# The experts' first biases loaded in their turned layout by four transfers from ScalarE's queue, in place of 16 transposes on TensorE and an eviction

## The edit

The 16 transposes on PE, their wait, the bank, the eviction on DVE and PE's later wait for it are gone, and so is SP's load of `bgu`. In their place ACT issues four transfers right behind `z_evac(1)`, one for each block q of 512 biases. Each writes 128 partitions x 32 experts x 4 values straight into the turned layout. Its longest run in memory is four floats, 16 bytes, so a transfer has 4096 runs and the four have 16384. In `bias_gu` the order of the 16 values of an expert is now block by block (q, c) instead of (pair, c, half), so `add_bias` reads its bias with a view of one dimension more. DVE waits for the four transfers before the first expert's tokens.

```
-            sp.dma_start(bgu, b_gate_up[0]).then_inc(small_in, 16)
...
-            pe.wait_ge(small_in, SMALL)
-            for pair in range(2):
-                for c in range(4):
-                    for half in range(2):
-                        a = pair * FF + half * BLK + c
-                        j = (pair * 8 + c * 2 + half) * EXPERTS
-                        tr = pe.transpose(B[7][:, j:j + EXPERTS], bgu[:, a:a + BLK - c:4], ident[0:EXPERTS, 0:EXPERTS])
-            tr.then_inc(bgu_ps, 1)
             z_unit(2)
...
             z_evac(1)
+            for q in range(4):
+                act.dma_start(bias_gu[:, :, q, :], b_gate_up[0][:, q * BLK:(q + 1) * BLK].rearrange("e (p c) -> p e c", c=4))\
+                    .then_inc(bgu_in, 16)
             z_evac(2)
...
-            dve.wait_ge(bgu_ps, 1)
-            dve.tensor_copy(bias_gu[:, :, :], B[7][:, :].rearrange("p (j e) -> p e j", e=EXPERTS)).then_inc(bgu_ok, 1)
...
-                    dve.tensor_tensor(gub[:, pair, :].rearrange("p (j s) -> p j s", s=SLOTS),
-                                      GU[pair][:, :].rearrange("p (j s) -> p j s", s=SLOTS),
-                                      bias_gu[:, bass.ds(e, 1), 8 * pair:8 * pair + 8].rearrange("p a j -> p (a j)")
-                                      .unsqueeze(2).to_broadcast([P, 8, SLOTS]), ALU.add).then_inc(bias_ok, 1)
+                    dve.tensor_tensor(gub[:, pair, :].rearrange("p (c h s) -> p c h s", c=4, h=2),
+                                      GU[pair][:, :].rearrange("p (c h s) -> p c h s", c=4, h=2),
+                                      bias_gu[:, bass.ds(e, 1), 2 * pair:2 * pair + 2, :].rearrange("p a h c -> p (a h) c")
+                                      .rearrange("p h c -> p c h").unsqueeze(3).to_broadcast([P, 4, 2, SLOTS]),
+                                      ALU.add).then_inc(bias_ok, 1)
...
             dve.wait_ge(bd_in, 32)
+            dve.wait_ge(bgu_in, 64)
             tokens_in(0)
```

More of the change, by code:

```diff
@@ L100, in build @@
         gain = sb("gain", [P, D])
-        bias_gu = sb("bias_gu", [P, EXPERTS, 16])
+        bias_gu = sb("bias_gu", [P, EXPERTS, 4, 4])
         raw = sb("raw", [P, RING, UNIT])
@@ L154, in build @@
         stage = fb("stage", [P, TT, D])
-        bgu = stage[0:EXPERTS, :, :].rearrange("p t n -> p (t n)")
         qmT = stage[0:QK, :, :].rearrange("p t n -> p (t n)").rearrange("p (h t) -> p h t", h=HEADS)
@@ L210, in build @@
         small_in = sem("small_in")
-        SMALL = 16 * 6
+        SMALL = 16 * 5
         bd_in = sem("bd_in")
@@ L230, in build @@
         nsin_ok = sem("nsin_ok")
-        bgu_ps = sem("bgu_ps")
-        bgu_ok = sem("bgu_ok")
+        bgu_in = sem("bgu_in")
         z_ps = sem("z_ps")
@@ L611, in _ @@
             gate_block()
-            pe.wait_ge(bgu_ok, 1)
             landed_front(pe, U_UP)
```

## The program it belongs to

```
h = rms_norm(x);  z = h @ w_in                      # 3688 columns, split among the heads and gates
x = x + (sigmoid(g_a) * (A @ w_a) + sigmoid(g_b) * (B @ w_b)) @ w_out
t = rms_norm(x)
for each expert e and the tokens that chose it:
    gu  = t @ w_gate_up[e] + b_gate_up[e]           # 2048 values: 1024 gate, 1024 linear
    glu = min(gu[:1024], 7);  lin = clip(gu[1024:], -7, 7)
    act = glu * sigmoid(1.702 * glu) * (lin + 1)
    y   = act @ w_down[e] + b_down[e]
x = x + gated sum of y;  out = rms_norm(x)
```

## Where the time went without the edit

| | |
|---|---|
| median of three runs | 1183.23 us (1181.96 to 1184.37) |
| profiled execution, its own time | 1181.82 us |
| span of its trace | 1180.0 us (1.82 us lie around it) |
| PE busy | 1102.3 us, 93% |
| DVE, ACT, POOL busy | 279.0, 164.0, 10.2 us |
| DMA | 431.22 MB, 365 GB/s over the span |

### Profiler output for the unedited kernel

The page is one execution under the profiler, slowest core; times in us unless marked ns, Lnnn a source line. Parts: engine busy times, 40 slices in busy tenths (PEclk is TensorE's granted clock), DMA queues, the critical chain, the costliest instruction groups (busy, mean ns, idle before and its releaser), DMA issues.

```text
span 1180.0 us, 13249 instructions
## 1 busy us (share of the span) xinstructions
PE 1102.3 (93%) x5094; PEld 473.9 (40%) x5094; DVE 279.0 (24%) x662; ACT 164.0 (14%) x341; POOL 10.2 (1%) x28
## 2 busy tenths in 40 slices
PE   7999999999999999999999999999999999999996
PEld 5578887633333333333333333333333333333332
DVE  2056432321111211111111111111111111111113
ACT  2144440210001000000000000000000000000002
POOL 0101000000000000000000000000000000000000
PEclk9999999999999999999999999999999999999998
DMA  9823313469999999999999999999999999999993
GB/s 307 315 75 147 136 72 126 160 288 405 429 429 430 427 427 430 429 428 427 429 429 429 427 427 430 429 428 427 429 429 430 427 427 430 429 428 427 429 429 158
DMA packets 43265, 431.22 MB, mean 365 GB/s; under 512 B 5808, under 2 KB 7984, under 8 KB 18640
## 3 DMA queue, kind: packets, MB, share of 16 engines
q1 hardware_dynamic: 42960, 430.46, 87.2%
q10 hardware_dynamic: 288, 0.52, 0.1%
HBM read 429.92 MB, written 1.05 MB: 365 GB/s over the span
## 4 chain that ended last, share of the span: by engine, by line
DMA 57%; PE 41%; DVE 1%; issue 1%; ACT 1%; SPq 0%; DVEq 0%; ACTq 0%
DMA raw<-in_w_gate_up 56%; PE bank L835 15%; PE bank L493 8%; PE bank L526 4%; PE bank L851 4%; PE bank L718 2%; PE bank L497 2%; PE bank L535 1%; PE bank L672 1%; PE bank L770 1%; PE bank L803 1%; DMA x_res<-in_x 1%; PE bank L736 0%; PE bank L813 0%; DVE x_res L1457 0%
## 5 line engine op out<-in xcount | busy, mean ns | idle before, releaser
L835 PE MATMUL bank<-raw,xT 128*64 128x512 f32 x2048 | 465.2, 598 | 56.0 <-DMA raw<-in_w_gate_up 54.4
L835 PEld LDWEIGHTS bank<-raw,xT 128*64 128x64 f32 x2048 | 137.9, 136 | 357.7 <-issue 230.7
L851 PE MATMUL bank<-raw,actT 128*64 128x512 f32 x1024 | 233.2, 597 | 0.0
L1408 DVE COPY ev_gu<-bank 128x512 f32<-128x512 f32 x32 | 22.1, 692 | 532.7 <-PE bank L835 532.7
L851 PEld LDWEIGHTS bank<-raw,actT 128*64 128x64 f32 x1024 | 71.7, 137 | 132.5 <-issue 126.7
L1401 DVE TENSOR_TENSOR gub<-bank,bias_gu 128x512 f32<-128x512 f32 x64 | 43.9, 686 | 169.5 <-PE bank L497 169.5
L1065 ACT COPY ev_gu<-bank 128x512 f32<-128x512 f32 x32 | 18.8, 586 | 413.3 <-PE bank L835 413.3
L803 PE MATMUL bank<-ev_dn,scat 64*128 64x512 f32 x256 | 64.3, 621 | 1.2 <-ACT ev_dn L1075 0.8
L770 PE MATMUL bank<-x_res,onehot 128*64 128x512 f32 x264 | 62.3, 592 | 0.0
L493 PE MATMUL bank<-hT,raw 128*128 128x256 f32 x256 | 58.9, 383 | 0.0
L493 PEld LDWEIGHTS bank<-hT,raw 128*128 128x128 f32 x256 | 47.5, 190 | 8.4 <-issue 2.5
(11 more groups left out here) (234 smaller groups left out, 594.1 us busy)
## 6 DMA issues: line engine op xcount, KB each, us to landing
raw<-in_w_gate_up SPq DMA_DIRECT2D x128, 2048.0 KB, 25.4
raw<-in_w_down SPq DMA_DIRECT2D x64, 2048.0 KB, 24.9
raw<-in_w_in SPq DMA_DIRECT2D x6, 2048.0 KB, 14.5
raw<-in_w_out SPq DMA_DIRECT2D x2, 2048.0 KB, 9.7
raw<-in_w_branch_mla SPq DMA_DIRECT2D x1, 2048.0 KB, 9.0
raw<-in_w_branch_dsa SPq DMA_DIRECT2D x1, 2048.0 KB, 7.8
raw<-in_w_in SPq DMA_DIRECT2D x1, 1664.0 KB, 16.8
x_res<-in_x SPq DMA_DIRECT2D x2, 512.0 KB, 4.9
```

Source lines behind the costliest of these rows:

```text
L835: mm = pe.matmul(GU[pair][half * SLOTS:(half + 1) * SLOTS, :], xT[:, c, b, :], w[:, at:at + BLK], start=u == 0 and k == 0, stop=last and k ...
L851: mm = pe.matmul(DN[half * SLOTS:(half + 1) * SLOTS, :], actT[:, c, u, :], w[:, at:at + BLK], start=u == 0 and c == 0, stop=u == DN_UNITS ...
L1408: dve.tensor_copy(ev_gu[:, 1, :], GU[1][:, :]).then_inc(lin_ev, 1)
```

## Timing with the edit

New time over old: 1.0149, so slower.

The change makes the kernel slower: median 1201.12 us (1200.38 to 1203.09, four runs) beside 1183.8 before; ratio 1.0149, 95% interval 1.0124 to 1.0175, so +17.6 us (14.7 to 20.7). The profiled execution took 1203.09 us, the longest of the four, where that of before was shorter than every run beside it, so the two traces differ by 21.3 us.

The account below looks back on a forecast made before the run. Bound: experts' weights arriving, 56% of the span, the rest mostly PE, whose early delays reach the end one for one. Stall 31.5 plus clock 1.7 gave +33.2 us on the profiled 1181.82: 1215 us, range 1188 to 1250.

Parts of the forecast that it names:

- The mechanism: Front, second stage: ACT's four issues delay its unit 2 copy, so PE's `z_unit(3)` starts 31.5 us later.
- The signs named for it: First issue under 1.2 us, 16384 more packets on ACT's queue, PE idle from 48 us, `add_bias` at most 0.7 us.
- how long ACT is held: ACT behind the copy at 33.20 us: held by the four issues from 33.9 to 80.9 us.
- What is left when an issue returns: ACT's queue: an issue returns when 90 packets an engine remain ahead, the fourth after 681 of 771.
- The price of a packet alone: ACT's 16-byte packets without a partner: 40 ns each, between 32 and 49; 464 of them take 18.6 us.
- Sharing: ACT's and SP's queues served in turn: 217 ACT packets at 126 ns, 27.3 us, to 62.3 us.
- The clock: PE's granted clock falls to 0.5 once after the idle wait, costing 1.7 us.
- The transposes' gain: PE's 16 transposes between `z_unit(1)` and `z_unit(2)` go: 2.03 us off the chain, but PE then only waits longer.
- Rival (a): ACT's issues return at once, no stall: -2.0 us, 1179.8 us; chance 0.12.
- Rival (b): Runs 8 KB apart in memory cost more, 100 ns each on ACT's queue: 1255.9 us; chance 0.11 for above 1250.
- Rival (c): Short stall: ACT's queue takes some 300 packets or its packets have precedence, 1182 to 1191 us; chance 0.05.

Follow-up runs that it names:

- late4: The change with its four transfers moved on ACT's queue from behind `z_evac(1)` to behind the gates' sigmoid; 1180.96 us, ratio 0.9974 to the kernel before.
- long_runs: The change with each of its four 64 KB transfers as 128 runs of 512 bytes, biases in another order; 1180.04 us, ratio 0.9968 to the kernel before.
- one_issue: The change with one transfer of all 16384 runs in place of four, same place and queue; 1181.75 us, ratio 0.9998 to the kernel before.
- micro2: The kernel before plus three successive ACT test transfers of 4096 16-byte runs near 172 us: as changed, spread in memory, spread in tile; landing 8.3, 4.1, 8.3 us.
- here2: The change with two of its four transfers left in place, the other two behind the gates' sigmoid; 1186.3 us, ratio 1.0027 to the kernel before.
- pool_here: The change with its four transfers issued from GpSimd's queue, ahead of its rotation, at the same time; 1179.98 us, ratio 0.9982 to the kernel before.
- here3: The change with three of its four transfers left in place, the fourth behind the gates' sigmoid; 1193.77 us, ratio 1.0075 to the kernel before.

## Afterwards

### Why the prediction was right

The forecast was +33.2 us, 1215; measured were +17.6 and 1201.12, inside the range of 1188 to 1250. The mechanism was right; the sum was nearly twice too large.

**Right, shown.** The mechanism: four issues ahead of a copy, each held by those ahead of it, PE waiting for the copy, the clock low behind the wait, the shift kept to the end. The signs named for it came: the first issue 0.48 us, the others returning one after the other, 16448 more packets on q10 (16384 and 64 signals), the same bias addition, the experts as long as before (892.7 us from the first bias addition to the last in both traces), PE idle until just behind ACT's next copy. The times named for the returns were late: near 56, 71 and 81 us, measured 50.19, 60.78 and 67.02. late4, long_runs and one_issue take away the place, the number of runs and the number of issues, and each takes away the loss.

**The term that was too large: how long ACT is held**, 47 us predicted (33.9 to 80.9), 31.8 measured (35.23 to 67.02). The DMA view of the changed kernel in six stretches (36 to 46 us, both queues; then ACT's queue in 58 to 64, and from 35 us to the second issue's return, to 58, and to the third and fourth issue's return):

```profile
q1 hardware_dynamic: 1784, 3.61, 100.7%
q10 hardware_dynamic: 1187, 0.02, 8.4%
...
q10 hardware_dynamic: 3972, 0.06, 34.4%
...
q10 hardware_dynamic: 4027, 0.06, 16.3%
...
q10 hardware_dynamic: 5377, 0.09, 13.9%
...
q10 hardware_dynamic: 7728, 0.12, 17.3%
...
q10 hardware_dynamic: 11706, 0.19, 20.3%
```

- *What is left when an issue returns.* I took 90 packets an engine. By the rows that end at a return 252, 483 and 732 of 257, 514 and 771 had passed: 5, 31 and 39 left. So there is no fixed number, and SP's 85 to 90 did not carry over to ACT's queue; what lets an issue return stays open. This makes the hold longer than I reckoned, 732 and not 681.
- *The price of a packet alone.* I took 40 ns, at least 32. From 58 to 64 us it was 16 x 6 / 3972 = 24 ns, below my lower bound. The rows I had the earlier trace rows priced small packets among others, and as micro2 shows, a price depends on the addresses. The 396 behind 58 us took 9.0 us (23 ns each); 464 had been reckoned at 18.6.
- *Sharing.* I had both queues served in turn, so that SP's packets are slowed. From 36 to 46 us SP's queue moved 3.61 MB, 94% of what the earlier trace rows give; ACT's got 1187 / 16 = 74 packets an engine, 135 ns each, where SP's got 1784 / 16 = 111. So they were not served in turn; I had the price of ACT's packet beside one of SP's nearly right (126 ns) and SP's loss wrong: SP was through with unit 7 by 48 us, ACT's packets had the engines to themselves from 48 to 50 and again from 58, not from 62.3, and by then 336 and not 217 had passed.

The first of these errors, and the clock below, made the loss longer than reckoned, the other two made it shorter. That they partly cancel, and that the sum came as near as it did, is luck.

**The clock** was under-sized: 3.1 us and not 1.7; the low stretch went on for nearly six us of work and not three and a half.

**The transposes' gain** of 2.0 us shows in late4 (0.9974, interval 0.996 to 0.9987, in which 0.998 lies). In the change it only made PE wait longer, as written.

**Rival (a)**, issues that return at once, is what one_issue does, and what ACT's own pair did: a transfer with nothing large ahead of it. The Trainium skill's sentence in "DMA: Bandwidth & Descriptors" (Issuing engines are not separate DMA queues), that the time to start a transfer "is usually small relative to the DMA itself", agrees with those (0.47 us for 32.2 us of transfer) and not with the change, where three issues took 14.4, 10.6 and 6.2 us for transfers that landed 14.0 to 26.6 us behind their issue. **Rival (b)**, runs dearer for their 8 KB steps, had the right suspicion with the wrong sign: the address does set the price, but it was below the rows'. **Rival (c)**, a short stall ending by 1191, did not come.

### What to carry to other kernels

A transfer's issue on a compute engine is cheap only if nothing with many runs stands ahead of it on that engine's queue: several such transfers in a row hold the engine, and with it whatever waits for the engine's next instruction. Count runs and not bytes, and ask who stands behind the second issue. Make it one transfer, put it where the engine idles, or give it to an engine that nobody waits for; each of the three took the whole 17 us away here.

### What was not expected of the hardware

What a run of 16 bytes costs an engine hangs on where it lies: 4096 runs within 2 KB of each row passed in about 7 us (27 ns a packet), the same number over 8 KB of each row in about 2 (8 ns; both micro2).

The granted clock can fall without a wait that would explain it. In one_issue's windows from 256 to 264 us, in which PE had hardly idled before, it stood at 0.69 and 0.50, where it was 1.00 before the change, and by SP's next loads 2.4 us were lost against late4, which had run level until then:

```profile
256.00:260.00 4.00, 4.00 (x16) 2.66 (x14) 1.12 (x2) 0.42 (x1) 0.00 (x0) 0.69 0.97 414
260.00:264.00 4.00, 2.57 (x7) 0.85 (x8) 3.55 (x7) 0.21 (x1) 0.00 (x0) 0.50 0.95 395
```

Such a dip is as large as the whole gain of the transposes. The traces of here2, long_runs and pool_here show it too: the clock's mean from 250 to 270 us is 0.83 in all four, 1.00 before and in late4, and from SP's first two loads of `w_down` to its next load it is 18.2 us in the four, 15.8 in before, late4, here3 and the change. So two traces can differ by 2.4 us there whatever was changed in the front. What sets it off stays open, and it was not tried.
